# Decoder trunk on eight cores: the softmax sums of a pair of heads move from ahead of the next queries to directly ahead of the pair's weighted values

### What does this kernel compute?

```
logits = einsum('bqhd,bkhd->bhqk', q_i, k) * scale
logits = logits + (c_i[..., :, None] - cum_t[..., None, :])
p = softmax(where(mask, logits, NEG_INF), axis=-1)
o = einsum('bhqk,bkhd->bqhd', p, v)
```

### What was edited?

1. TensorE: in turns 1 to 6 `sums(p - 1)` stands behind `keys(p + 1, 1)`, directly ahead of `weighted_values(p - 1)`.
2. The sums of pairs 0 to 5 go to the bank of the queries of pair p + 2, columns 288 to 432. They wait until VectorE has read those queries (`q_step`) in place of `o_done`. Weighted values of these pairs no longer wait for `inv_done`. The next users of that bank do: `queries(p + 1)` from turn 2 on, and the value tiles of that bank.
3. VectorE: `inverse_sums(p - 1)` stands behind `sums(p)` instead of ahead of `q_scaled(p + 1)`, for turns 1 to 6.
4. `sum_tmp` has two buffers, so VectorE's `sums(p)` waits for the sum product of pair p - 2 instead of p - 1.

```diff
-        PV_BANKS, SUM_BANKS = [6] * (PAIRS - 1) + [4], [6] * (PAIRS - 1) + [5]
+        PV_BANKS = [6] * (PAIRS - 1) + [4]
+        SUM_BANKS = [proj_bank(PROJ["q", p + 2]) for p in range(PAIRS - 2)] + [6, 5]
...
-            return bank(SUM_BANKS[p])[:, QN:Q2]
+            return bank(SUM_BANKS[p])[:, Q2:Q2 + QN]
...
-                if p:
-                    dve.wait_ge(sum_full, p)
+                if p > 1:
+                    dve.wait_ge(sum_full, p - 1)
...
                 if p < PAIRS - 1:
                     attn_part(p - 2)
-                    inverse_sums(p - 1)
                     q_scaled(p + 1)
                     shifted(p, 0)
                     shifted(p, 1)
                     split_until(U["k", p + 1] + 3)
                     sums(p)
+                    inverse_sums(p - 1)
                     attn_out(p - 1)
...
+                if proj[n][0] == "q" and proj[n][1] > 2:
+                    pe.wait_ge(inv_done, proj[n][1] - 2)
+                elif proj[n][0] == "v" and proj_bank(n) in SUM_BANKS[:PAIRS - 2]:
+                    pe.wait_ge(inv_done, min(V_PAIR[proj[n][1]], PAIRS - 2))
...
-                if SUM_BANKS[p] in PV_BANKS[:p]:
+                if p < PAIRS - 2:
+                    pe.wait_ge(q_step, 2 * (p + 2) + 1)
+                if p == PAIRS - 2:
                     pe.wait_ge(o_done, p)
...
-                    if p:
-                        sums(p - 1)
                     queries(p + 1)
                     keys(p + 1, 1)
                     if p:
+                        sums(p - 1)
                         weighted_values(p - 1)
```

More of the change, by code:

```diff
@@ L182, in build @@
         SC = HT + 4608
-        sum_tmp = at("sum_tmp", [P, NT * Q2 // 2], F32, SC)
+        sum_tmp = [at(f"sum_tmp{i}", [P, NT * Q2 // 2], F32, off) for i, off in enumerate((SC, LP + 23040))]
         max_all = at("max_all", [P, Q2], F32, SC + 4608)
@@ L926, in sums @@
                         dve.wait_ge(sum_step, 3 * p + step)
-                    a = logit[p % 2] if step == 0 else sum_tmp
-                    dve.tensor_tensor(sum_tmp[:, 0:n], a[:, 0:n], a[:, n:2 * n], ALU.add).then_inc(sum_step, 1)
+                    a = logit[p % 2] if step == 0 else sum_tmp[p % 2]
+                    dve.tensor_tensor(sum_tmp[p % 2][:, 0:n], a[:, 0:n], a[:, n:2 * n], ALU.add).then_inc(sum_step, 1)
             split_until(6)
@@ L938, in _ @@
             maximum(1)
-            inverse_sums(0)
             q_scaled(2)
@@ L944, in _ @@
             sums(1)
+            inverse_sums(0)
             attn_out(0)
@@ L1201, in sums @@
                 for half in range(2):
-                    mm = pe.matmul(sum_psum(p)[half * HD:(half + 1) * HD, :], ones[:, 0:HD], sum_tmp[:, half * QN:(half + 1) * QN],
+                    mm = pe.matmul(sum_psum(p)[half * HD:(half + 1) * HD, :], ones[:, 0:HD], sum_tmp[p % 2][:, half * QN:(half + 1) * QN],
                                    start=True, stop=True)
```

### Where does the old version spend its time?

The page is one execution under the profiler, slowest core; times in us unless marked ns, Lnnn a source line. Parts: engine busy times, 40 slices in busy tenths (PEclk is TensorE's granted clock), DMA queues, the critical chain, the costliest instruction groups (busy, mean ns, idle before and its releaser), DMA issues.

```text
span 514.5 us, 8633 instructions; the slowest of 8 cores (511.6 to 514.5 us)
## 1 busy us (share of the span) xinstructions
PE 501.4 (97%) x3540; PEld 450.7 (88%) x3540; DVE 346.7 (67%) x470; ACT 331.7 (64%) x560; POOL 21.1 (4%) x30
## 2 busy tenths in 40 slices
PE   8999999999999999999999999999999999999994
PEld 5998868899888998889999999999999888888883
DVE  2964467631359107567288999985787877898873
ACT  5946784622764236655367899875556679897861
POOL 0000000000000000000000400000000000000000
PEclk9989999999999999999999999999999999999998
DMA  7912412110312021131299999878887499999951
GB/s 200 302 54 81 156 54 83 42 42 0 108 58 82 2 82 42 43 124 42 68 296 340 340 329 330 262 239 297 268 281 227 114 288 328 339 333 322 335 190 41
DMA packets 27430, 92.11 MB, mean 179 GB/s; under 512 B 3584, under 2 KB 5120, under 8 KB 27392
## 3 DMA queue, kind: packets, MB, share of 16 engines
q1 hardware_dynamic: 27104, 91.42, 54.7%
q10 hardware_dynamic: 288, 0.16, 0.1%
HBM read 91.04 MB, written 0.52 MB: 178 GB/s over the span
## 4 chain that ended last, share of the span: by engine, by line
PE 76%; DVE 16%; ACT 3%; issue 2%; DMA 2%; SPq 0%; DVEq 0%; ACTq 0%
PE acc L1251 10%; DVE w_lob L787 9%; PE acc L1166 6%; PE acc L1167 6%; PE acc L1168 5%; PE acc L1146 5%; PE acc L1147 4%; PE acc L1148 4%; PE acc L1254 4%; PE acc L1223 3%; PE acc L1466 3%; PE acc L1501 3%; PE acc L1499 3%; PE acc L1468 3%; PE acc L1500 3%; PE acc L1467 3%
## 5 line engine op out<-in xcount | busy, mean ns | idle before, releaser
L787 DVE TENSOR_TENSOR w_lob<-w_rawb,w_hib 128x1024 fp32r<-128x1024 f32 x138 | 164.2, 1231 | 20.5 <-ACT w_hib L514 20.2
L514 ACT ACTIVATE w_hib<-w_rawb 128x1024 fp32r<-128x1024 f32 x138 | 138.3, 1048 | 5.6 <-DMA w_rawb<-in_weights 5.5
L1251 PE MATMUL acc<-h_parts,w_hib 128*128 128x288 f32 x256 | 62.9, 336 | 0.8 <-DVE act_sb L1000 0.8
L1251 PE MATMUL acc<-hidden_parts,w_hib 128*128 128x288 f32 x256 | 63.0, 340 | 0.0
L588 ACT ACTIVATE logit<-acc,neg_decay_cols,key_scale 128x144 f32<-128x144 f32 x128 | 48.1, 485 | 17.0 <-PE acc L1223 16.9
L1254 PE MATMUL acc<-hidden_parts,w_lob 128*128 128x144 f32 x256 | 58.0, 232 | 0.0
L1254 PE MATMUL acc<-h_parts,w_lob 128*128 128x144 f32 x256 | 55.0, 235 | 0.6 <-DVE h_parts L986 0.6
L1146 PE MATMUL acc<-w_hia,x_gain_parts 128*128 128x256 f32 x192 | 54.8, 286 | 0.0
L1147 PE MATMUL acc<-w_hia,x_gain_parts 128*128 128x256 f32 x192 | 54.3, 283 | 0.0
L1148 PE MATMUL acc<-w_loa,x_gain_parts 128*128 128x256 f32 x192 | 54.3, 283 | 0.0
L1166 PE MATMUL acc<-x_gain_parts,w_hia 128*128 128x512 f32 x128 | 51.6, 403 | 0.0
(11 more groups left out here) (197 smaller groups left out, 1023.1 us busy)
## 6 DMA issues: line engine op xcount, KB each, us to landing
w_rawb<-in_weights SPq DMA_DIRECT2D x138, 512.0 KB, 9.0
w_rawa<-in_weights SPq DMA_DIRECT2D x21, 512.0 KB, 3.4
x_stage<-in_x_t SPq DMA_DIRECT2D x7, 512.0 KB, 11.0
w_vg_raw<-in_w_vg SPq DMA_DIRECT2D x7, 136.0 KB, 11.2
residual<-in_x_own SPq DMA_DIRECT2D x1, 576.0 KB, 6.0
w_rawq<-in_weights SPq DMA_DIRECT2D x1, 512.0 KB, 3.8
gain_row<-in_gain_out SPq DMA_DIRECT2D x1, 512.0 KB, 11.4
out<-y_nat SPq DMA_DIRECT2D x2, 256.0 KB, 2.2
```

Source lines behind the costliest of these rows:

```text
L514: act.activation(hi[:, :], raw[:, :], ACT.Copy).then_inc(w_hi, 1)
L787: dve.tensor_tensor(lo[:, :], raw[:, :], hi[:, :].bitcast(F32), ALU.subtract).then_inc(w_lo, 1)
L1251: wide = lambda: pe.matmul(dst[:, 0:Q2], hi[:, w], src[:, k * Q2:(k + 1) * Q2], start=first, stop=last)
```

### How fast was the old version?

| | |
|---|---|
| median of 3 runs | 516.24 us (515.06 to 516.5) |
| profiled execution | 516.25 us, span of its slowest core 514.5 us |
| TensorE busy | 501.4 us, 97% of the span |
| VectorE, ScalarE busy | 346.7 us, 331.7 us |
| pair loop, turns 1 to 7 | about 67 to 256 us of the span |
| granted TensorE clock | 0.994 of full speed on that core |

### What did the forecast say?

TensorE's stream was taken to bound the kernel: 516.25 us, less 2.04 (0.59 - 0.25 = 0.34 us a turn, six turns), plus 0.2 for stalls at value tile 1, gives 514.4 us; range 513.2 to 516.4.

### Did it help?

New time over old: 0.9957, so close to no change.

The changed kernel takes 514.38 us (median of 8 runs, 513.72 to 514.97) against a predicted 514.4. The ratio to the kernel before, of runs taken side by side, is 0.9957 (95% interval 0.9943 to 0.9971): 0.43% less, about 2.2 us, beyond the 0.3% that count as a difference here. Executions that one die lengthens at a lower granted clock stand outside all ratios here (the kernel before had one of 580.62 us, beside a median of 516.91). On another chip the ratio came out as 0.9961 (0.9948 to 0.9974).

A forecast was written before the change was run, and what follows sets the result against it.

The forecast's parts named there:

- What bounds the loop: Turns 1 to 7: TensorE's stream bounds; a microsecond out of it is one of the kernel, if nobody else becomes late.
- The old place: Between keys and queries on TensorE: sums cost 0.59 us a turn, the passage falling from 1.13 to 0.54 us.
- The new place: Directly ahead of the weighted values: the four sum matmuls cost 0.25 us a turn, as in turn 7.
- The first rival: Sums at the head of the weighted values cost 0.40 us a turn: 515.3 us in all; chance 0.16.
- The sign that the prediction named: At the new place, 0.25 us from first sum matmul to first weighted value; 0.40 would show the sums keeping their price.
- the rule of the Trainium skill on row groups: At the new place, four bare 137 ns weight loads, 0.55 us a turn; as a rival 517.5 us, chance 0.02.
- The stall at value tile 1: Turns 2 and 4: wait for the later reciprocal (107.81 against 107.83 us in turn 2) almost met; 0.1 us each.
- VectorE gains only 0.34 us, for want of the maximum: VectorE's subtraction could start 0.97 us earlier but needs GpSimd's maximum, ending at 99.37; it moves by 0.34 us.
- about 9.6 us: Sign on VectorE: the reciprocal ends about 9.6 us behind the end of GpSimd's maximum.
- Behind the loop: After TensorE's last value product everything shifts by its gain; rival, transfers absorb it: 516.2 us, chance 0.08.
- The reason given for the 0.59 us: At the old place: four matmuls of two f32 products plus a change of form, 128*128 to 128*64 and back.
- The slow rival: At value tile 1: VectorE's additions wait for exponentials, two stalls of 2.4 us, 519.0 us; decides from 1.8 each; chance 0.04.

The follow-up runs named there:

- the price put back: Changed kernel with two more f32 products of the sums' shape, results unused, ahead of the queries in turns 1 to 6: 516.57 us, ratio to before 1.0022.
- the variant with both products in one half: Changed kernel with two more f32 products of 64 weight columns at the sums' old place, both in the array's first column half: 519.43 us, executed once.
- the kernel that kept the bank: Changed kernel with the moved sums left in bank 6, which they share with the weighted values: 562.47 us, measured once.

### Why the prediction held, and where it was off

- **What bounds the loop.** TensorE's stream, turn by turn: right. 2.00 us out of the turns are 2.0 us out of the span, and VectorE's new order is worth nothing by itself (turn 3 with the price put back: 18.65 = 18.41 + 0.24).
- **The old place, 0.59 us a turn.** Right to the hundredth: the passage fell to 0.54, and rose to 1.13 when like products were put back.
- **The new place, 0.25 us a turn.** Measured 0.24, as part of the block from the first sum to the first value product. The first rival (0.40) would have shown there. The sign that the prediction named, the distance from the first sum to the first weighted value, is 0.29 and not 0.25: it takes in a part of the way in, and is not the cost. By the rule of the Trainium skill on row groups (page "TensorE: Matmul & The Clock Gate", section "The mechanism") four loads would lie bare here. The trace doesn't agree: the whole block grew by 0.24 us, less than half of the 0.55 that four loads of 137 ns take.
- **The stall at value tile 1, 0.1 us each in turns 2 and 4.** The timing was right: counted from the scores of turn 2 (86.91 before, 86.60 changed), the reciprocal was to end at 20.90 us with the load due at 20.92, and both came at 20.92. The size was too large: 0.04 us each. This is the mis-sized term, 0.2 where 0.08 was measured, and with 0.24 for 0.25 it explains why the forecast said 1.84 us and the trace says 2.00.
- **VectorE gains only 0.34 us, for want of the maximum.** As it came, 0.33 us in turn 2: it now waits for GpSimd, which in the kernel before ended at 99.37 us, up to 0.4 us a turn. (The "about 9.6 us" from the maximum's end to the reciprocal's is a small slip: 9.7 by the prediction's own rows, and 9.7 measured.)
- **Behind the loop.** Nothing was given back, though the transfers run at full share there: 512.5 - 223.42 = 289.1 us from the scores of turn 7 to the end of the span, as many as before (514.5 - 225.40). The output stage starts 1.97 us earlier (254.08 us; before 256.05).
- **The reason given for the 0.59 us.** "A change of form" is only a part of it. The experiments say that it is plain f32 and 64 columns together that stop the weight loads, and that the same products with 128 columns would still have cost 0.48 us of the 0.59 there. The price was read from a row, so it held; had the sums been widened to 128 columns to spare the change of form, the reason would have misled.

That the median, 514.38 us, stands 0.02 us from the forecast is luck. The forecast gain was 1.84 us, the spans gave 2.0 and the ratio 2.2, and medians of one kernel on two chips lay 1 us apart (514.38 and 513.43). What was forecast well are the terms.

The slow rival did not come about: VectorE's additions wait for the exponentials twice, as before (3.2 us; 3.6 before), in turns 0 and 7, and not in turns 2 and 4. But with the reciprocal 1.0 us later the gain was gone.

### What carries over to other kernels?

Where an engine is saturated, short products of another kind between two long streams can cost more than twice what they cost among their own kind (here 0.59 us and 0.24); the cost is read from start to start across the passage, with a place in the same trace that makes the passage without them. Putting them beside products of their own kind needs a bank or buffer in which nobody waits for their reader, and that reader's new place is where to look for the next wait. Of two edits for the same end, moving the products and widening them, only the one with rows in the trace can be priced.

### What did the runs show that was not expected?

Four matmuls of two f32 products with 64 weight columns take 0.25 us inside their stream when the two products use different halves of the array's columns. In the variant with both products in one half they took 0.63 us including the way out, against 0.39 with both halves, 0.24 more for the same work. Plain f32 products of 128 columns show no idle time ahead of them between projections, yet cost 0.10 us a matmul of 144 columns where the projections' type costs 0.07. And in the kernel that kept the bank, the granted clock was 0.50 for a stretch behind a gap of 5 us, and the weighted values there took 1.4 us more, on top of the gap (turn 3 of core 2).
